# Weight matrices laid out one run per partition and transfer, and three of the four modulation pieces issued after x tile 3

## The edit

The host lays out `w_in`, `w_ada` and `w_out` so that what one partition reads in one transfer lies in one run of DRAM; before, it was 8 (or 4, or 2) rows of the matrix. The tiles in the core's memory keep their shapes. The four swapped columns groups for the rotary key, which GpSimd copied, are now columns of the host's first `w_in` block, so that this transfer carries 448 columns, not 416. Modulation pieces two to four and both `x_m` pieces are issued after GpSimd's constants, when tile 3 has landed; piece one stays at its place.

```diff
-            for c in range(4):
-                eng.dma_start(out=wadab[:, 2 * c:2 * c + 2, :], in_=wada_v[:, 2 * c:2 * c + 2, 0:2048]).then_inc(d_wada[c], 16)
-            for i in range(2):
-                eng.dma_start(out=wxm[:, :, 256 * i:256 * i + 256], in_=win_v[:, :, C_XM + 256 * i:C_XM + 256 * i + 256]).then_inc(d_wxm[i], 16)
+            def modulation_weights(c):
+                eng.dma_start(out=wadab[:, 2 * c:2 * c + 2, :], in_=wada_v[0][:, 2 * c:2 * c + 2, :]).then_inc(d_wada[c], 16)
+
+            modulation_weights(0)
...
+            e.wait_ge(d_xt[3], 16)
+            for c in range(1, 4):
+                modulation_weights(c)
+            for i in range(2):
+                eng.dma_start(out=wxm[:, :, 256 * i:256 * i + 256], in_=win_v(AT_X + 2048 * i, 256)).then_inc(d_wxm[i], 16)
...
-            eng.dma_start(out=WBa[:, :, 0:416], in_=win_v[:, :, 0:416]).then_inc(d_wba, 16)
+            eng.dma_start(out=WBa[:, :, 0:448], in_=win_v(0, 448)).then_inc(d_wba, 16)
...
-                eng.dma_start(out=wadag[i], in_=wada_v[:, 4 * i:4 * i + 4, 2048:3072]).then_inc(d_wada[4 + i], 16)
-            e.wait_ge(d_wba, 16)
-            for to, fr in SWAP:
-                eng.tensor_copy(out=WBa[:, :, 416 + to:424 + to], in_=WBa[:, :, C_KR + fr:C_KR + fr + 8]).then_inc(p_watt, 1)
+                eng.dma_start(out=wadag[i], in_=wada_v[1][:, 4 * i:4 * i + 4, :]).then_inc(d_wada[4 + i], 16)
...
-                        eng.dma_start(out=WBb[:], in_=win_v[:, :, C_ZA:C_ZA + 512]).then_inc(d_watt, 16)
+                        eng.dma_start(out=WBb[:], in_=win_v(AT_ZA, 512)).then_inc(d_watt, 16)
...
-                        eng.dma_start(out=WBa[:], in_=win_v[:, :, C_OM:C_OM + 512]).then_inc(d_wom, 16)
+                        eng.dma_start(out=WBa[:], in_=win_v(AT_OM, 512)).then_inc(d_wom, 16)
...
-                        eng.dma_start(out=WBb[:], in_=win_v[:, :, C_ZM:C_ZM + 512]).then_inc(d_wzm, 16)
+                        eng.dma_start(out=WBb[:], in_=win_v(AT_ZM, 512)).then_inc(d_wzm, 16)
...
-                    e.wait_ge(p_watt, 4)
...
-                    eng.dma_start(out=wout[:, 4 * n:4 * n + 4, :], in_=wout_d.rearrange("(c p) n -> p c n", p=128)[:, 4 * n:4 * n + 4, :]).then_inc(d_wout[n], 16)
+                    eng.dma_start(out=wout[:, 4 * n:4 * n + 4, :], in_=wout_d[:, 4 * n:4 * n + 4, :]).then_inc(d_wout[n], 16)
```

More of the change, by code:

```diff
@@ L62, in build_nc @@
     vecs_d = dram("vecs", [128, NV])
-    wada_d = dram("w_ada", [D, 3 * D])
-    win_d = dram("w_in", [D, 2464])
+    wada_d = dram("w_ada", [128, 24 * D])
+    win_d = dram("w_in", [128, 8 * 2496])
     wqb_d = dram("w_qb", [128, 2, 4, 256])
     wkvb_d = dram("w_kvb", [128, 2, 8, 64])
-    wout_d = dram("w_out", [D, D])
+    wout_d = dram("w_out", [128, 8, D])
     wgate_d = dram("w_gate", [128, 12, 16])
@@ L73, in build_nc, with win_v @@
     gate_d = nc.dram_tensor("gate_scratch", [D], F32, kind="Internal").ap()
-    win_v = win_d.rearrange("(c p) n -> p c n", p=128)
+    AT_X, AT_ZA, AT_OM, AT_ZM = 3584, 7680, 11776, 15872
+    def win_v(at, n):
+        return win_d[:, at:at + 8 * n].rearrange("p (c n) -> p c n", n=n)
     def sbx(stack, name, shape, dt=F32):
@@ L144, in build_nc @@
     wbdT = [xcT[:, i, 0:512].rearrange("p (h n) -> p h n", n=128) for i in range(3)]
-    wada_v = wada_d.rearrange("(c p) n -> p c n", p=128)
+    wada_v = [wada_d[:, 0:16 * D].rearrange("p (c n) -> p c n", n=2 * D), wada_d[:, 16 * D:24 * D].rearrange("p (c n) -> p c n", n=D)]
     wadab = ycatT
@@ L153, in build_nc @@
     RING = bank_of[0:4]
-    SWAP = ((0, 8), (8, 0), (16, 24), (24, 16))
     def ntile(j):
@@ L186, in build_nc @@
     d_xt = [sem("d_xt%d" % i) for i in range(6)]
-    d_wba, p_watt = sem("d_wba"), sem("p_watt")
+    d_wba = sem("d_wba")
     d_in, p_in, p_pre, v_pre, d_pre = sem("d_in"), sem("p_in"), sem("p_pre"), sem("v_pre"), [sem("d_pre%d" % i) for i in range(2)]
@@ L2080, in make_in_maps @@
     w_kvb = np.ascontiguousarray(inp["w_kvb"][0].astype(np.float32).reshape(128, 8, 2, 64).transpose(0, 2, 1, 3))
+    win = inp["w_in"][0].astype(np.float32).reshape(8, 128, 2464).transpose(1, 0, 2)
+    first = np.concatenate([win[:, :, 0:416], win[:, :, C_KR + swap]], axis=2)
+    w_in = np.ascontiguousarray(np.concatenate([p.reshape(128, -1) for p in (first, win[:, :, C_XM:C_XM + 256], win[:, :, C_XM + 256:C_XM + 512],
+        win[:, :, C_ZA:C_ZA + 512], win[:, :, C_OM:C_OM + 512], win[:, :, C_ZM:C_ZM + 512])], axis=1))
+    wada = inp["w_ada"][0].astype(np.float32).reshape(8, 128, 3072).transpose(1, 0, 2)
+    w_ada = np.ascontiguousarray(np.concatenate([wada[:, :, 0:2048].reshape(128, -1), wada[:, :, 2048:3072].reshape(128, -1)], axis=1))
+    w_out = np.ascontiguousarray(inp["w_out"][0].astype(np.float32).reshape(8, 128, 1024).transpose(1, 0, 2))
     maps = []
@@ L2086, in make_in_maps @@
             x=np.ascontiguousarray(inp["x"][b]), ctx=np.ascontiguousarray(inp["ctx"][b]), ccT=ccT, vecs=vecs,
-            w_ada=np.ascontiguousarray(inp["w_ada"][0]), w_in=np.ascontiguousarray(inp["w_in"][0]),
+            w_ada=w_ada, w_in=w_in,
             w_qb=w_qb, w_kvb=w_kvb,
-            w_out=np.ascontiguousarray(inp["w_out"][0]), w_gate=np.ascontiguousarray(inp["w_gate"][0].reshape(12, 128, 16).transpose(1, 0, 2)),
+            w_out=w_out, w_gate=np.ascontiguousarray(inp["w_gate"][0].reshape(12, 128, 16).transpose(1, 0, 2)),
             b_gate=np.ascontiguousarray(inp["b_gate"][0].reshape(1, 16)),
```

## The computation

```
shift, scale, gate = split((silu(c) @ w_ada + b_ada), 3)       # w_ada: 1024 x 3072
u  = (layer_norm(x) * g_in + b_in) * (1 + scale) + shift       # x: 2048 x 1024 per core
uc = the same for ctx (256 x 1024) with c_ctx
q_a, kv_a, k_r, z_a, x_m, o_m, z_m = split(u @ w_in)           # w_in: 1024 x 2464
att = attention with rotary keys k_r, over 256 + 2048 keys
xc = silu(conv3(x_m)); q, k, v, gates from xc and x_m; h = mLSTM forward + backward
y = concat(att * silu(z_a), (ln(sigmoid(o_m) * h) + skip * xc) * silu(z_m)) @ w_out
out = layer_norm(ALPHA * h_in + gate * y) * ln_g + ln_b
```

## Baseline

| what | before |
|---|---|
| median of three runs (lowest, highest) | 607.17 us (606.68, 630.54) |
| the profiled execution: its own time, span of its slowest core | 608.67 us, 607.0 us |
| spans of the eight cores | 597.2 to 607.0 us |
| busy on the slowest core: TensorE, VectorE, ScalarE, GpSimd | 530.9, 433.8, 447.6, 292.8 us |
| DMA packets, bytes, mean rate | 33664, 52.11 MB, 86 GB/s |
| of these the software queue (issued by GpSimd) | 9872 packets, 14.27 MB |

### One profiled run, no edit

One profiled execution on the slowest core, in us unless ns is written; L12 is line 12 of the kernel. 1 busy time (PEld: TensorE's weight loads), 2 busy tenths in 40 slices (PEclk: granted clock), 3 DMA queues, 4 the chain that ended last, 5 costly groups with the idle time before them and its releaser, 6 DMA issues. The chain is left out here.

```text
span 607.0 us, 16366 instructions; the slowest of 8 cores (597.2 to 607.0 us)
## 1 busy us (share of the span) xinstructions
PE 530.9 (87%) x5440; PEld 317.4 (52%) x5531; DVE 433.8 (71%) x1154; ACT 447.6 (74%) x667; POOL 292.8 (48%) x307
## 2 busy tenths in 40 slices
PE   0278899978978999999999988999999999999985
PEld 0254555644545555555466665565555555555542
DVE  2744876447886647778787766678877887787786
ACT  2054755546666555666599999999999999999963
POOL 5000177934555232222122567766667666666614
PEclk9979899978999999999999999999999999999999
DMA  8998553824006431000057632211342222112123
GB/s 173 204 162 231 210 127 42 203 71 71 0 3 109 78 47 25 2 1 2 4 126 155 126 90 72 70 37 36 106 141 71 71 69 77 51 54 72 36 71 138
DMA packets 33664, 52.11 MB, mean 86 GB/s; under 512 B 2696, under 2 KB 24208, under 8 KB 33456
## 3 DMA queue, kind: packets, MB, share of 16 engines
q1 hardware_dynamic: 23712, 36.80, 19.5%
q0 software_dynamic: 9872, 14.27, 15.0%
HBM read 51.16 MB, written 10.49 MB: 102 GB/s over the span
## 5 line engine op out<-in xcount | busy, mean ns | idle before, releaser
L1871 ACT ACTIVATE PT<-pair 128x1024 bf16<-128x1024 f32 x245 | 236.8, 1035 | 4.1 <-PE pair L1799 3.0
L1799 PE MATMUL pair<-Qh,Kn 128*128 128x512 bf16 x406 | 122.7, 378 | 4.9 <-ACT PT L1871 1.6
L1815 PEld LDWEIGHTS pair<-VA,PT 128*128 128x128 bf16 x1960 | 87.2, 97 | 45.0 <-issue 0.7
L1815 PE MATMUL pair<-VA,PT 128*128 128x65 bf16 x1960 | 95.3, 193 | 0.0
L947 POOL TENSOR_TENSOR Vw<-Vtm,wt 128x516 bf16<-128x516 bf16 x36 | 37.8, 1054 | 78.9 <-PE pair L1099 73.7
L1823 PE MATMUL pair<-wout,ycatT 128*128 128x512 bf16 x236 | 66.3, 379 | 0.8
L1177 ACT ACTIVATE Cs<-Cst,Et 128x129 bf16<-128x129 f32 x128 | 40.8, 394 | 10.6 <-DVE Cst L1280 10.6
L1871 ACT ACTIVATE wkv<-pair 128x1024 bf16<-128x1024 f32 x43 | 44.7, 1040 | 1.0 <-PE pair L1799 0.4
L1799 PEld LDWEIGHTS pair<-Qh,Kn 128*128 128x128 bf16 x432 | 32.5, 97 | 21.6 <-issue 5.3
L1799 PE MATMUL pair<-Qh,Kh 128*128 128x512 bf16 x134 | 40.4, 378 | 3.3 <-ACT PT L1871 1.4
L1280 DVE SCALAR_TENSOR_TENSOR Cst<-Cst,Et,pair 128x129 f32<-128x129 f32 x136 | 37.9, 341 | 4.9 <-PE pair L1089 4.9
(11 more groups left out here) (289 smaller groups left out, 1153.3 us busy)
## 6 DMA issues: line engine op xcount, KB each, us to landing
ycatT<-w_ada POOLq DMA_DIRECT2D x6, 1024.0 KB, 22.0
extra<-x SPq DMA_DIRECT2D x6, 512.0 KB, 11.6
Kh<-x SPq DMA_DIRECT2D x6, 512.0 KB, 12.8
out<-uT SPq DMA_DIRECT2D x12, 256.0 KB, 2.4
uT<-x SPq DMA_DIRECT2D x10, 256.0 KB, 3.2
out<-xcT SPq DMA_DIRECT2D x10, 256.0 KB, 2.4
qnT<-x SPq DMA_DIRECT2D x4, 512.0 KB, 7.4
WBb<-w_in POOLq DMA_DIRECT2D x2, 1024.0 KB, 8.2
```

The source lines that it names most:

```text
L1799: m = eng.matmul(SC[pair_no(g)][:, 512 * k:512 * k + 512], lhsT=KA[hp][a][:, kt * 128:kt * 128 + 128], rhs=Qh[a], start=True, stop=True)
L1815: m = eng.matmul(ACC[:, t, 0:65], lhsT=PT[slot_no(g)][:, k, 128 * t:128 * t + 128], rhs=VA[:, kt, 2 * hp + a, 0:65], start=(kt == 0 and t ...
L1871: eng.activation(out=PT[slot_no(g)].rearrange("p k t -> p (k t)"), in_=SC[pair_no(g)][:], func=AF.Exp, scale=ATT_SCALE).then_inc(a_exp, 1)
```

## A guess before measuring

The landing of the modulation weights was taken to bound the first 46 us. Layout 2 us, x_m pieces 0.5 us and tile 6 wait 0.5 us sum to 3 us: 604 us, with 598 to 609 us holding 8 times in 10.

## On the chip

New time over old: 1.0035, so close to no change.

| what | before | after |
|---|---|---|
| median (lowest, highest) | 606.93 us (605.28, 630.54), 12 runs | 609.55 us (607.12, 676.22), 12 runs |
| ratio of after to before, 95% interval | | 1.0035 (1.0019 to 1.0052) |
| the profiled execution: own time, span of the slowest core | 608.67, 607.0 us | 611.49, 608.1 us |
| spans of the eight cores, mean | 601.2 us | 603.8 us |
| DMA packets, of these on the software queue | 33664, 9872 | 29696, 5904 |

The kernel became slower by 0.35%, some 2 us. The ratio leaves out a few disturbed runs on both sides, such as the one of 676.22 us. The packet records on the software queue (the one that GpSimd issues to) fell from 9872 to 5904 with nearly the same bytes, 14.27 and 14.34 MB: the layout did make longer packets.

What follows compares the result with a forecast made beforehand.

Steps and rivals of the forecast that it cites:

- The landing of the modulation weights bounds the front: In the first 46 us, the weights' landing sets the time, the last piece at about 42.7 us; the queue, not an engine.
- the rest of the kernel passes a shift on: After the first 46 us, the rest of the kernel should pass on the 3 us gained: 604 us.
- Tile 3 should land near 13 us: Tile 3, read at 19.91 us before, lands near 13 us; transposes of six tiles some 5 us earlier, off the path.
- Piece one and six tiles keep the engines busy until GpSimd issues the rest: Ahead of the last modulation piece: same bytes and DMA engines kept busy, so order alone brings 0 us.
- The layout shortens the pieces by 5%, 2 us: Modulation pieces, already reading 8 KB rows: the layout saves an estimated 5% of 37.4 us, about 2 us.
- 0.5 us from the x_m pieces: The x_m pieces read 1 KB rows before but still write 512 bytes at a time: 0.5 us gained.
- 0.5 us from the wait behind tile 6: TensorE's wait of 2.19 us behind the load of tile 6: 0.5 us of it gained.
- Later transfers and GpSimd's copies are off the path, 0 us: Later transfers and GpSimd's four small copies lie off the path: 0 us.
- The way to the other side: Tile 3 late, software queue dry (3 us), TensorE starting projections at the lower clock (3 us): 613 us; slower by over 2%: 0.03.

## Looking back

### Why the prediction was wrong: the late issue was not free, and the layout gave nothing

The forecast was 604 us (598 to 609), a gain of 3 us; the kernel went from 606.93 to 609.55 us, ratio 1.0035 (1.0019 to 1.0052). **The main cause is the late issue.** Modulation pieces two to four wait for x tile 3, which is read at 20.4 us on core 0; piece one, the only one in GpSimd's queue, is in at 3.1 + 15.2 = 18.3 us. The queue stands empty until the next piece flows at about 23.5 us, the 16 DMA engines are 0.58 busy from 20 to 24 us where they were 1.03 (in the mean of the cores 0.73 and 1.03), and the last piece lands at 46.1 us and not at 42.7. With this order put into the old kernel alone the time rose by 1.0043 (1.0028 to 1.0058); with the same order and the wait moved to tile 1, at 10.2 us, when the queue still has work, the ratio was 1.000 (0.9984 to 1.0017). In the profiles, one execution each, the order alone makes the transposes of tiles 10 and 11, the last step of the front that is followed here, 1.0 us later, the whole change 2.7 us; what the long packets of piece one add to it in the changed kernel was not isolated.

Point by point:

- *The landing of the modulation weights bounds the front, and the rest of the kernel passes a shift on.* Right for the kernels before and after. In the mean of the cores the last modulation matmul starts 3.3 us later (42.4 to 45.7) and the transposes of tiles 10 and 11 start 2.7 us later (75.8 to 78.5); from there to the end it is 525.4 us in both. Where 0.6 us came back was not isolated. On core 0, which no longer has a gap of 2.19 us in the projections, 2.2 us came back.
- *Tile 3 should land near 13 us with three pieces out of its way, and the transposes of the first six tiles come 5 us earlier.* This step failed. On core 0 tile 3 was read at 20.4 us after, 19.9 before, and at 20.0 with the order alone; the transposes of tiles 4 and 5 ran at 34.7 us, 34.2 before. GpSimd's queue serves its pieces one after the other: with three pieces behind it piece one landed at 19.9 us, without them, in the old layout, at 20.7. So pieces two to four never stood in the way of tile 3; piece one did, and it stayed. While both queues have work they take turns packet by packet: 114 and 120 packets in four microseconds before, 64 and 65 after. The Trainium skill ("DMA: Bandwidth & Descriptors", section "Queues, rings and completion order") has this rule: each DMA engine round-robins between its queues at packet granularity. The trace agrees.
- *Piece one and six tiles keep the engines busy until GpSimd issues the rest, so the order brings 0 us.* This is the step that gave the sign, and it failed. The order costs: ratio 1.0043 by itself. Six tiles do keep the engines of core 0 at 0.94 from 16 to 20 us, but GpSimd issues the next piece only at 20.85 us, when tile 3 has landed, and its packets flow 2.6 us later. With tiles 4 and 5 right behind tile 3 the engines stood still for more than a microsecond around 23 us. The whole loss is not shown to be idle time, though. The kernel before has a dip of its own, 0.56 from 28 to 32 us on core 0 and on three more cores in some measure, of which no run tells the cause; from 12 to 40 us the engines are busy 26.9 us in the mean of the cores, where it was 27.9. The weights alone in flight also came more slowly: in the three stretches of 4 us from 28 to 40 us they were written at 154, 154 and 166 GB/s in the mean of the cores, with the order alone at 150, 154 and 166, but at 163, 170 and 168 with the wait for tile 1, and at 175 and 173 in the kernel before from 32 to 40 us. Why the late issue goes with a lower rate, and how the 3.3 us divides between the two, was not isolated.
- *The layout shortens the pieces by 5%, 2 us.* This term of the sum was 0. The rows of 8 KB became runs of 16 KB, and with the same late issue the weights came at the same rate out of both, by the 154, 154 and 166 GB/s against 150, 154 and 166 named above. With the new layout, the packets kept at 4 KB and the order of before the ratio to before was 1.0012 (0.9997 to 1.0027): no gain. The Trainium skill ("HBM Reference", section "Specifications (TRN2)") gives about 358 GB/s per core with both cores of a memory domain at work. What is read is twice what is written here, so an estimate from 150 to 175 GB/s written is 300 to 350 GB/s read, a little below that figure, which would leave a better layout of rows that were long already little to win; no run shows the limit itself.
- *Missed altogether: longer packets take the engines' time from the other queue.* The layout alone, with the pieces issued early, cost 1.5% (1.0129 to 1.0171), 9 us, although its last piece landed 2.6 us earlier than before. The x tiles got 0.26 MB in four microseconds and not 0.43, tile 5 was read at 40.7 us on core 0 (29.3 before), and the transposes, which stand ahead of the modulation matmuls in TensorE's program, became the path. With the packets cut back to 4 KB nearly all of this was gone. In the changed kernel only piece one shares the engines with the tiles (tile 2 is read at 18.7 us on core 0, 14.8 before), and the cost grows with the pieces that do: 1.0035 with one and 1.0073 with two, both with the late issue of the others, 1.015 with all four. So the late issue hides most of this cost and puts its own in its place: 1.0035 with both parts, 1.0043 with the order alone, which the intervals do not tell apart.
- *0.5 us from the x_m pieces, 0.5 us from the wait behind tile 6.* Neither was measured by itself. The gap of 2.19 us that the second rested on was core 0's: before, tile 6 is read at 55.6 us there, at 48.3 to 52.8 us on the seven others.
- *Later transfers and GpSimd's copies are off the path, 0 us.* Right: from the transposes of tiles 10 and 11 to the end it is 525.4 us in both.
- *The way to the other side: tile 3 late, the queue dry, 3 us; the lower clock, 3 us.* The dry queue is what happened, and the last modulation matmul starts 3.3 us later; tile 3 itself was hardly later than before, 20.4 against 19.9 us on core 0. The granted clock from 40 to 50 us was lower, 0.67 where it was 0.94 on core 0, a mix of the levels of 1.2 and 2.4 GHz, with TensorE waiting 3.18 us for the last piece; but what it costs is contained in the 2.7 us of the front, and was not isolated. This way had the right mechanism, and its 613 us were left outside the stated range.

### What to carry to other kernels

When transfers are held back so that others may pass, count what the held queue still has in flight, and add the time from an issue to its first packet, here 1.2 to 2.7 us: the gate should open before the queue has drained, not when the favoured transfer has landed. In these traces the two queues shared the DMA engines by packets and not by bytes, so a layout that doubles the packet length of one stream takes bandwidth from the other; look first at which stream the next step waits for. Longer runs in DRAM brought nothing where the rows were long already and the engines full, and the weights that landed 2.6 us earlier in the kernel with the layout alone came with a kernel that was 9 us slower.

### What was not expected of the hardware

- Queues share by turns: with 8 KB packets against 4 KB ones the tiles' queue got a third of the bytes written (0.26 of 0.76 MB in 4 us), with 4 KB against 4 KB one half (0.44 of 0.89 MB), at equal counts (64 and 64, 125 and 123).
- One queue almost alone nearly fills the engines: in the changed kernel the x tiles moved 1.22 MB from 16 to 20 us on core 0, 305 GB/s, beside 0.05 MB of weights, so that tiles 4 and 5 were gone before the weights flowed again.
- From an issue on GpSimd's empty queue to the first weight packet it took 2.6 us on core 0 and 1.2 to 2.7 us on the eight cores of the changed kernel. No run tells what sets this time.
- GpSimd took 544 ns to issue a 1 MB piece in the new layout and 716 ns in the old (medians on core 0).
